# Expert tiles: the low half of every second early tile is made by an accumulating DMA instead of a VectorE subtraction

### What does this kernel compute?

```python
def peer_ffn(h, wq, subkeys, u_tab, v_tab):
    q = (h @ wq).reshape(bsz, s, PEER_HEADS, 2, PEER_KEY_DIM // 2)
    s1 = jnp.einsum('bshd,kd->bshk', q[:, :, :, 0], subkeys[0]).astype(f32)
    s2 = jnp.einsum('bshd,kd->bshk', q[:, :, :, 1], subkeys[1]).astype(f32)
    v1, i1 = lax.top_k(s1, PEER_TOPK)
    v2, i2 = lax.top_k(s2, PEER_TOPK)
    ...
    best, pos = lax.top_k(cand, PEER_TOPK)
    ...
    gate = jax.nn.softmax(best, axis=-1).astype(h.dtype)
    ...
    def expert_block(args):
        hx, ex, gx = args
        act = jax.nn.gelu(jnp.einsum('td,tkd->tk', hx, u_tab[ex]))
        return jnp.einsum('tk,tkd->td', act * gx, v_tab[ex])
```

### Which lines change?

For the tiles 3, 5, ..., 35 of the first pass VectorE makes no low half. ScalarE first writes the negated high half into the low half's buffer (`scale=-1.0`, rounded like the high half), then the high half as before. GpSimd then starts a DMA that reads the same tile of `peer_u` once more from DRAM and adds it to that buffer. TensorE waits for the high half and this transfer. The buffer of the tile is free for its next load after ScalarE's two copies. In VectorE's plan each of these 17 tiles has 1.2 us more of the choosing. GpSimd's queue issues these transfers ahead of, and between, the gathers of rows.

```diff
+    BY_DMA = list(range(3, 36, 2))
...
+        negated, added = m.sem("expert_high_negated"), [m.sem(f"expert_w_added{b}") for b in range(2)]
+
+        def lows_to(n):
+            return n + 1 - sum(k <= n for k in BY_DMA)
...
                 for n in range(TILES):
                     plan.tile = n
-                    if n >= 2:
+                    if n >= 2 and n not in BY_DMA:
                         low(n)
...
                         time = TILE_TIME if plan.listed is None else TILE_TIME_BESIDE_DOTS
+                        time += 1.2 if n in BY_DMA else 0.0
...
                 for n in range(2 * TILES):
-                    if n >= RING:
-                        sp.wait_ge(wl_ready, n - RING + 1)
+                    if n - RING in BY_DMA:
+                        sp.wait_ge(negated, BY_DMA.index(n - RING) + 1)
+                        sp.wait_ge(wh_ready, n - RING + 1)
+                    elif n >= RING:
+                        sp.wait_ge(wl_ready, lows_to(n - RING))
...
+                def add_w(n):
+                    if n not in BY_DMA:
+                        return
+                    i = BY_DMA.index(n)
+                    pool.wait_ge(negated, i + 1)
+                    pool.dma_start(wl[:, n % RING, :], io["peer_u"][0][n * P:(n + 1) * P, :], accum_op=ALU.add)\
+                        .then_inc(added[i % 2], 16)
+
+                for n in range(plan.listed + RING):
+                    add_w(n)
                 pool.wait_ge(pack_ready, 1)
...
                         own_u_rows(asked)
                         asked += 1
+                    add_w(n + RING)
...
                 def scores(n):
                     b = n % RING
-                    pe.wait_ge(wl_ready, n + 1)
+                    if n in BY_DMA:
+                        i = BY_DMA.index(n)
+                        pe.wait_ge(wh_ready, n + 1)
+                        pe.wait_ge(added[i % 2], 16 * (i // 2 + 1))
+                    else:
+                        pe.wait_ge(wl_ready, lows_to(n))
...
                     act.wait_ge(w_loaded[n % RING], 16 * (n // RING + 1))
+                    if n in BY_DMA:
+                        act.activation(wl[:, n % RING, :], w_sb[:, n % RING, :], ACT.Copy, scale=-1.0).then_inc(negated, 1)
                     act.activation(wh[:, n % RING, :], w_sb[:, n % RING, :], ACT.Copy).then_inc(wh_ready, 1)
```

More of the change, by code:

```diff
@@ L2882, in _ @@
                         pe.wait_ge(al_ready, g + 1)
-                    pe.wait_ge(wl_ready, TILES + n + 1)
+                    pe.wait_ge(wl_ready, lows_to(TILES + n))
                     first, last = n == 0, n == TILES - 1
```

### Where does the old version spend its time?

How to read it: one execution, slowest core, us unless ns; L and a number is a source line. 1 busy time by engine, 2 the same in 40 slices (tenths; PEclk the granted TensorE clock), 3 DMA queues, 4 the chain that set the end, 5 groups by cost and what they waited for, 6 DMA issues and landing times. The chain is left out here.

```text
span 3655.0 us, 46514 instructions
## 1 busy us (share of the span) xinstructions
PE 3308.5 (91%) x18811; PEld 2594.7 (71%) x18811; DVE 2606.1 (71%) x3318; ACT 1266.7 (35%) x1467; POOL 414.2 (11%) x393
## 2 busy tenths in 40 slices
PE   7989878989889998999999979898999998999898
PEld 5756646788889998778777768666874674543676
DVE  5856768889999997678788854746446444894664
ACT  3323233334445554444444343312322111100333
POOL 0011101100121221133232100011000110000000
PEclk8889889999999999999999989999999999999899
DMA  9974367847989999899999765223645215442663
GB/s 358 379 274 139 115 224 285 314 167 251 330 322 353 363 362 362 322 371 382 369 376 379 274 205 195 80 76 108 216 162 190 67 31 147 138 154 94 220 222 150
DMA packets 294613, 870.30 MB, mean 238 GB/s; under 512 B 33584, under 2 KB 108436, under 8 KB 242432
## 3 DMA queue, kind: packets, MB, share of 16 engines
q1 hardware_dynamic: 257616, 670.64, 51.7%
q0 software_dynamic: 34320, 190.40, 13.6%
q10 hardware_dynamic: 2464, 6.29, 0.5%
HBM read 820.22 MB, written 46.38 MB: 237 GB/s over the span
## 5 line engine op out<-in xcount | busy, mean ns | idle before, releaser
L2489 DVE TENSOR_TENSOR expert_w_low<-expert_w,expert_w_high 128x2048 fp32r<-128x2048 f32 x256 | 585.5, 2287 | 151.1 <-ACT expert_w_high L2916 148.7
L2824 PE MATMUL bank<-h_halves,expert_w_high 128*128 128x384 f32 x2048 | 610.4, 369 | 61.7 <-DVE expert_w_low L2489 61.5
L2916 ACT ACTIVATE expert_w_high<-expert_w 128x2048 fp32r<-128x2048 f32 x256 | 490.4, 1916 | 443.7 <-DMA expert_w<-in_peer_v_dram 298.8
L294 DVE TENSOR_TENSOR weights_low<-weights,weights_high 128x1024 fp32r<-128x1024 f32 (+4 forms) x288 | 338.2, 1177 | 297.4 <-ACT weights_high L277 294.0
L2825 PE MATMUL bank<-h_halves,expert_w_low 128*128 128x192 f32 x2048 | 519.7, 254 | 0.0
L277 ACT ACTIVATE weights_high<-weights 128x1024 fp32r<-128x1024 f32 (+4 forms) x288 | 293.6, 1022 | 468.3 <-PE bank L322 385.2
L2824 PEld LDWEIGHTS bank<-h_halves,expert_w_high 128*128 128x128 f32 x2048 | 393.3, 192 | 72.5 <-DVE expert_w_low L2489 72.1
L2825 PEld LDWEIGHTS bank<-h_halves,expert_w_low 128*128 128x128 f32 x2048 | 399.6, 195 | 0.0
L2893 PE MATMUL bank<-expert_w_high,gated_acts_halves 128*128 128x512 f32 x512 | 203.0, 396 | 22.4 <-DVE expert_w_low L2489 22.1
L2895 PE MATMUL bank<-expert_w_high,gated_acts_halves 128*128 128x512 f32 x512 | 201.0, 393 | 0.0
L2894 PE MATMUL bank<-expert_w_low,gated_acts_halves 128*128 128x512 f32 x512 | 200.9, 392 | 0.0
(11 more groups left out here) (741 smaller groups left out, 6460.5 us busy)
## 6 DMA issues: line engine op xcount, KB each, us to landing
expert_w<-in_peer_u_dram SPq DMA_DIRECT2D x128, 1024.0 KB
expert_w<-in_peer_v_dram SPq DMA_DIRECT2D x128, 1024.0 KB
weights<-in_ada_w_dram SPq DMA_DIRECT2D x88, 512.0 KB, 9.2
weights<-in_w_out_dram SPq DMA_DIRECT2D x32, 1024.0 KB, 13.3
weights<-in_w_in_dram SPq DMA_DIRECT2D x32, 960.0 KB, 8.7
weights<-in_w_in_dram SPq DMA_DIRECT2D x32, 928.0 KB, 9.8
weights<-in_w_in_dram SPq DMA_DIRECT2D x56, 512.0 KB, 7.3
s_gates_w<-in_w_in_dram SPq DMA_DIRECT2D x56, 512.0 KB, 3.5
```

The lines of the kernel that those rows point to most:

```text
L294: dve.tensor_tensor(self.low[:, u % self.UNITS_HELD, :, 0:n], self.buf[b][:, k:k + self.UNIT, 0:n], self.high[:, u % self.UNITS_HELD, :, 0 ...
L2489: dve.tensor_tensor(wl[:, n % RING, :], w_sb[:, n % RING, :], wh[:, n % RING, :], ALU.subtract).then_inc(wl_ready, 1)
L2824: pe.matmul(o[:, 0:2 * DENSE], uh[:, b, k, :], acts.both[:, k, :, 0:DENSE], start=(k == 0), stop=False)
L2916: act.activation(wh[:, n % RING, :], w_sb[:, n % RING, :], ACT.Copy).then_inc(wh_ready, 1)
```

### How fast was the old version?

| | |
|---|---|
| median of 3 runs | 3662.87 us (3655.67 to 3663.2) |
| the profiled execution, span | 3655.0 us |
| TensorE (PE) busy | 3308.5 us, 91% |
| VectorE (DVE) busy | 2606.1 us, 71% |
| ScalarE (ACT) busy | 1266.7 us, 35% |
| GpSimd (POOL) busy | 414.2 us, 11% |
| high halves, ScalarE | 256 of 1916 ns |
| low halves, VectorE | 256 of 2287 ns |
| DMA, both directions | 870.30 MB, mean 238 GB/s |

### What happened to the run time?

The kernel now needs 1.1% more time.

The changed kernel takes 3707.07 us (3702.58 to 3713.18, 4 runs) where the kernel before takes 3663.03 us (median of 4 by now): a ratio of 1.0111, 95% interval 1.0087 to 1.0135. The medians are 44 us apart; by the ratio it is 41 us. The profiled execution has a span of 3711.4 us.

A forecast was written before the change was run, and what follows sets the result against it. TensorE was taken to set the pace from 790 to 830 us, with VectorE full from 870 to 1030. Sum: 3662.9 + 10 (latency) - 20 (VectorE's relief) = 3653 us, range 3630 to 3698.

The forecast's parts named there:

- VectorE's relief is worth 20 us: First pass: of 38.9 us taken off VectorE, about half, 20 us, returns as TensorE idle time between 870 and 1100 us.
- the tile has two tiles' time, 9.1 us, to get ready: First pass: with three buffers tile n+3 is split only when tile n is multiplied, leaving two tiles, 9.1 us.
- the transfer takes 9 us: New path of the low half: GpSimd's 1 MB transfer takes 9 us, estimated between 6.6 and 12.1, making the path 11.2 us.
- the prediction's own formula: Time of two tiles, one on the new path: 4.55 + 11.2/2 = 10.2 us, not 9.1; 10 us over some nine pairs.
- VectorE's pace hides the latency in the later pairs: Later pairs of the first pass: latency adds nothing, so only some nine pairs pay 1.1 us each, 10 us.
- strongest other way: Adding transfer takes 13 us, sharing DMA engines with loads and gathered rows; end near 3693 us; slower given 0.37.
- The other side as told: All 17 pairs: 13 us transfers make two tiles 12.2 us, costing 50 us; near 3693 us; slower given 0.37.

### Why was the prediction wrong?

The prediction was 3653 us, range 3630 to 3698; measured were 3707 us against 3663. The main cause is that an adding DMA is a dear transfer, and TensorE stands until it has landed. It holds the 16 DMA engines 5.4 us per tile where a copy of the same bytes holds them 2.9 us, and lands after 11.8 us instead of 8.5. With the 17 transfers made plain copies and every wait kept, the kernel took 3669.01 us, ratio 1.0009 instead of 1.0111.

- **That VectorE's relief is worth 20 us: open in size, wrong in place.** With the transfers cut to 64 KB the kernel gained 11 us (ratio 0.9971), and this is after a stall of 12 us at tile 21 in that trace, so an estimate of the relief by itself is 11 + 12 = 23 us, near the forecast. It came in other places than forecast: 9 us between tiles 1 and 20, which had been said to gain nothing, and 14 us between tiles 100 and 127, where the last matmuls of the gate building came at 1317 us instead of 1352; not in the stretch from 870 to 1100 us.
- **That the tile has two tiles' time, 9.1 us, to get ready: right in mechanism.** The eight early transfers alone made the kernel 15 us slower (1.0041); with the same eight sent to a buffer that nobody reads, and VectorE subtracting again, it was 1.0015.
- **That the transfer takes 9 us: this step failed.** It landed after 11.8 us at the median, 19.0 at worst. The estimate came from plain transfers (6.6 us for half a megabyte, 12.1 for one), and a plain copy in the same place lands in 8.5 us: for a copy the 9 us was right. In the prediction's own formula 11.8 us gives 4.55 + (2.24 + 11.8) / 2 = 11.6 us for two tiles instead of 9.1, 2.5 us a pair. The traces agree: from tile 1 to 20 the change fell 16.1 us further behind the kernel before, and with 64 KB it gained 9.3 us on it, 25 us apart or 2.8 us for each of nine pairs.
- **That VectorE's pace hides the latency in the later pairs: this step failed too, and it is the larger part.** The nine late transfers cost about 26 us of the 41 of 1.0111. From 870 us on they landed after 12.7 us at the median, and the gathered rows after 11 to 14 us where they took 6.2 before. TensorE stood 31 us for the transfers of the tiles 21, 25, 27, 31 and 33, and the loss of 31 us between tiles 20 and 35 comes at these five tiles. In the kernel before it had waited 24 us for VectorE in that stretch, and only 5 us of such waits were left.
- **What makes the late landings so long is in part open.** That the transfers share the DMA engines with loads and gathers, which the prediction named only in its strongest other way, is one reason: plain copies in the same places landed after 8.6 us and lost 9 us from tile 20 to 35 instead of 31. The order in GpSimd's queue is another: of 64 KB transfers the one issued behind two gathers landed after 12.9 us and cost 12 us. No run put the gathers and the transfers in different queues. A count of DMA time comes close to the loss: before the change the DMA engines were idle for 0.42 x 116 = 49 us between 754 and 870 us, where eight additions want 8 x 5.4 = 43, and for 0.12 x 160 = 19 us between 870 and 1030, where nine want 49, 30 too many, and nine copies 26, 7 too many. But it gives nothing for the 16 us lost early, nor for the 8 us that the 64 KB transfers lost late, so it is a hint and not shown. With the late transfers sent to a buffer that nobody reads, 31 us were lost as well, but before other tiles, because VectorE waited for rows that GpSimd had asked for 27 us later than in the kernel before (13 of them the lag of that whole trace).
- **What was left out: the clock.** After a standstill before a late transfer matmuls started 0.54 us apart instead of 0.29. The granted clock from 870 to 1030 us fell from 0.99 to 0.87, and TensorE was busy 26 us longer over the kernel with the same number of matmuls.
- **The other side as told** (a landing of 13 us because of shared DMA engines, 50 us for the transfers, less the relief: 3693 us) had the mechanism of the late landings and about their length. It came within 14 us, lay near the edge of the range and was held for the less likely.

### What carries over to other kernels?

Before work is moved from an engine to a DMA, count the DMA engines' idle time in that very stretch, and charge an adding transfer about 1.9 times the time of a copy, as measured here. Ask also what stands before and behind it in the queue that issues it. Where the buffers give a tile only two tiles' time, take the landing under load, of the same kind of transfer, rather than a mean over others. A busy engine is worth relieving only as far as the next limit: with nearly free transfers 38.9 us off VectorE were worth 11 us net here. And a run in which nobody waits for a transfer can lose the same time by another wait: see at which tiles the time goes before it is taken for the same cause.

### What did the runs show of the hardware?

- A DMA that adds 1 MB from DRAM into SBUF held the 16 engines for 5.4 us against 2.9 us for a copy (from 800 to 870 us, beside tile loads), and landed after 11.8 us against 8.5 us (medians of 17, beside tile loads and gathers).
- A transfer of 64 KB landed after 4.6 us at the median but after 12.9 us when it was issued behind two gathers of 1 MB from the same engine.
- ScalarE's negated copy took the time of its plain copy, 1902 against 1906 ns (medians between 750 and 1000 us).
